# Moving 46 columns of the samples' spectral transform into the main tiles, and the merge-gate weights behind the last activation load

## The chip, the cores and the metric

The kernel runs on all eight NeuronCores of one Trainium2 chip. Each core takes one prompt (8192 tokens) and two samples (4096 tokens each), with its own copy of the weights, and no core talks to another. The metric is the device time in microseconds of the slowest core.

## The reference, cut to what matters

One encoder layer, then a final RMSNorm. D_MODEL is 1024, and the combined projection has 5888 columns.

```
h = rmsnorm(x, g_norm);  z = h @ w_in
u_f, gate_f, qkv_na, gate_na, q_ca, gate_ca, g_merge = split(z)      # 384, 384, 1152, 384, 256, 256, 3072
y_f  = (real(fft2(u_f over positions and 96 channels, 4 groups)) * silu(gate_f)) @ w_f_out
y_na = (neighbourhood_attention(q, k, v, rpb) * silu(gate_na)) @ w_na_out
y_ca = (attention into 256 memory tokens * silu(gate_ca)) @ w_ca_out
merged = sum_b sigmoid(g_merge_b) * y_b
y = rmsnorm(x + merged @ w_out, g_final)
```

The Fourier branch needs every position of a sequence before its first output exists. So it is computed ahead of everything that reads it, from x alone.

## The kernel before, in words

**Spectral stage** (`pe_spectral`, `act_spectral`, `dve_spectral`, `pool_spectral`, `sp_spectral`). A sequence is seen as a grid of rows by 64 columns c. Column c of the prompt is one tile of 128 rows; column c of both samples together is another. Two neighbouring columns are a pair: `NPAIR` is 67 (32 of the prompt, 3 of the memory tokens, 32 of the samples), so there are 134 tiles, u. For each pair SP loads 1 MB of x (`x_load`, L674; a ring of four). ACT squares it (L508), GpSimd makes the reciprocal root (L660, L662), DVE casts x to bf16 (L553) and scales a 128x128 DFT table by that root (L559). TensorE multiplies the x tile by the table (`pe_T`, L373: 8 matmuls of 128 columns into two banks), DVE evicts both halves (`dve_H`, L572), and TensorE multiplies by the projected Fourier weights Wp (`pe_proj`, L383: 8 matmuls of 392 columns). ACT evicts the result (L515) and stores it to `gd` in DRAM (`g_store`, L491, on ACT's queue).

**Units.** The transform over c is done by 35 units, four frequencies each: 17 of the prompt (J = 0 to 16), 9 of each sample (J = 17 to 34). A unit loads a slice of `gd` (`g_load`, L692, on SP's queue, ring GC of two), runs up to 16 matmuls of 196 columns against the twiddle table Rt (`pe_unit2`, L430), is evicted by ACT and DVE in natural and in mirrored order (L451, L453), and is stored to `yn` and `ym` (`y_store`, L477, on ACT's queue). The prompt's units run inside the spectral stage, one behind every third tile from tile 78 on (`TILE_OF`). The samples' 18 units run behind it, inside the first four steps of the main loop (`PRO`, L824 on), and need all 128 columns of the samples first.

**Weights.** GpSimd's queue loads the float32 weights and casts them on the way. `pool_weights` (L633) loads Win, the 5504 columns of w_in without the Fourier ones, in 16 halves of a 128-row block, one behind every third pair. 3072 of these columns are the merge gates. The branch weights Wf, Wn, Wc (L666) and Wo (L1173) lie where Rt lay, so they wait for the units.

**Main loop** (`pe_main` and its likes). 128 tiles of 128 tokens, i = -4 to 128, software-pipelined: step i projects k and v of tile i + 4, does q, scores and gates of tile i + 1, the three gated branches of tile i (six pieces u: `pe_gate`, 8 matmuls of 512 columns each, then `pe_branch`), and the output projection of tile i - 1 (`pe_out`, L821). All transposes are DMA transposes on SP's queue, which runs its list in order. SP's list in step i (`sp_main`, L1217) is: mT (merged of tile i - 1), hT (normalized x of tile i + 4), the load of xe, abT (attention outputs of tile i), four or eight small loads of the Fourier output, the load of xl (the residual x of tile i, into `XL[i % 2]`), and FT. The finished y of tile i - 2 is stored from the same `XL[i % 2]` by GpSimd at the end of step i - 1 (L1183).

Banks 4 to 7 hold the scores; banks 4 and 7 are free between the exponentials of score pieces 0 to 7 and the next scores.

Of the kernel before, what the change touches and what calls it, by code (L numbers as in the profile page):

```python
# [11 lines left out]
D = 1024  # L12
# [4 lines left out]
SCRATCH = 8192  # L17
BASE = 8320
# [9 lines left out]
def _consts():  # L28
# [21 lines left out]
    rt[:, :65, 1, 0], rt[:, :65, 1, 1] = np.sin(th), np.cos(th)  # L50
    order = list(range(0, 33, 2)) + list(range(1, 33, 2))
# [69 lines left out]
NPAIR, NTILE = 67, 134  # L121
# [13 lines left out]
def _mpos(J, i):  # L135
    return (2 - (J - 1) % 3) * 4 if i == 0 else (2 - J % 3) * 4 + 4 - i


def _mirrored(J, half):
    kind, b, j = UNITS[J]  # L140
    H = KINDS[kind]['H']
    out = []
    for kk in range(2):
        i = 2 * kk + half
        if i < len(_k1s(J)) and 0 < 4 * j + i < H - 1:
            out.append((kk, _mpos(J, i)))
    if len(out) == 2 and out[0][1] != out[1][1] + 2:
        return [out[:1], out[1:]]
    return [out] if out else []


def _has_mirror(J):
    return len(_k1s(J)) == 4


T_EV = [[1 + len(_mirrored(J, h)) if len(_k1s(J)) > h else 0 for h in range(2)] for J in range(len(UNITS))]
# [4 lines left out]
N_GC = [sum(1 + (len(_k1s(k)) > 1) for k in range(J + 1) if k % 2 == J % 2) for J in range(len(UNITS))]  # L161
N_YM = [sum(_has_mirror(k) for k in range(J) if k % 3 == J % 3) for J in range(len(UNITS))]
TILE_OF = {78 + 3 * J: J for J in range(17)}
TILE_OF_J = [78 + 3 * J for J in range(17)]
PRO = {-4: range(17, 22), -3: range(22, 27), -2: range(27, 31), -1: range(31, 35)}
NU = len(UNITS)
SEQ_LH = ((128, 65), (64, 33), (64, 33))
N_YB = [sum(4 if k < 64 else 8 for k in range(n + 1) if k % 2 == n % 2) for n in range(NT_ALL)]
GST = [sum(w % 3 == r for w in range(32)) for r in range(3)]
GST_ALL = [sum(w % 3 == r for w in range(64)) for r in range(3)]  # L170


def build_nc():
# [34 lines left out]
    with ExitStack() as es:  # L208
# [13 lines left out]
        o_L, o_T, o_M = 88064, 121856, 142336  # L222
        Win = [at('Win%d' % k, 11008 * k, [128, 5504], BF16) for k in range(8)]
        Wo = at('Wo', o_L, [128, 8, D], BF16)
        Wf = at('Wf', o_L + 17408, [128, 3, D], BF16)
        Wn = at('Wn', o_L + 23552, [128, 3, D], BF16)
        Wc = at('Wc', o_L + 29696, [128, 2, D], BF16)
# [14 lines left out]
        JK = ring('junk', [o_M + 40960, o_M + 75712], [128, D], BF16)  # L242
        F1S = ring('f1s', [o_M + 43008 + 256 * i for i in range(4)], [128, 128], BF16)
        HS = ring('hs', [o_M + 44032 + 2048 * i for i in range(2)], [128, 8, 128], BF16)
        Wp = at('Wp', o_M + 48128, [128, 8, 392], BF16)
        GS = ring('gs', [o_M + 54400 + 1568 * i for i in range(3)], [128, 2, 392], BF16)
        GC = ring('gc', [o_M + 59104 + 3136 * i for i in range(2)], [128, 2, 2, 392], BF16)
        YN = ring('yn', [o_M + 65376 + 1568 * i for i in range(2)], [128, 4, 196], BF16)
        YM = at('ym', o_M + 68512, [128, 12, 196], BF16)
        ident = at('ident', o_M + 73216, [128, 128], BF16)  # L250
        F1 = {k: at('f1_' + k, o_M + 73472 + 512 * i, [128, 128], F32) for i, k in enumerate('psm')}
        cs96 = at('cs96', o_M + 75008, [96, 98], BF16)
        Wf1 = at('Wf1', o_M + 59104, [128, 8, 384], BF16)
        WFT = ring('WfT', [o_M + 65376, o_M + 66400], [96, 4, 128], BF16)
        gn_t = at('gn_t', o_M + 75232, [128, 8], F32)
        gmm_t = at('gmm_t', o_M + 75264, [128, 8], F32)
        SA = ring('sa', [o_M + 75328 + 32 * i for i in range(4)], [128, 2], F32)
        SS = ring('ss', [o_M + o for o in (75232, 75264, 75296, 75488)], [128, 1], F32)
        SSF = ring('ssf', [o_M + 75520 + 32 * i for i in range(2)], [128, 1], F32)
        RDN = at('rdn', o_M + 75584, [128, 6], F32)  # L260
        RDC = at('rdc', o_M + 75616, [128, 6], F32)
# [25 lines left out]
        JF = at('jf', o_M + 71392, [128, D], BF16)  # L287
# [3 lines left out]
        mh = at('mh', o_M + 75648, [128, 2], F32)  # L291
        ep = at('ep', o_M + 75680, [128, 2], F32)
        THF = at('thf', o_M + 75712, [128, 384], F32)

        s_const, s_f1, s_gnb = sem('const_loaded'), sem('f1_loaded'), sem('gn_gf_loaded')
        s_id, s_wf1, s_wkv, s_win = sem('ident_loaded'), sem('wf1_loaded'), sem('wkv_loaded'), sem('win_loaded')
        s_rt = [sem('rt_loaded%d' % i) for i in range(2)]
        s_wl, s_wo = sem('branch_weights_loaded'), sem('wo_loaded')
# [8 lines left out]
        s_gc = [sem('g_loaded%d' % i) for i in range(2)]  # L307
        s_yn = [sem('y_natural_stored%d' % i) for i in range(2)]
# [13 lines left out]
        s_rc = sem('R_copied')  # L322
# [22 lines left out]
        TB = lambda J: (6, 7) if J < 17 or J % 2 == 0 else (0, 1)  # L345
# [57 lines left out]
        def pe_unit2(pe, J):  # L403
# [6 lines left out]
            if J == 17:  # L410
                pe.wait_ge(s_rc, 16)
                pe.wait_ge(a_ht, 2 * NTILE)
            pe.wait_ge(s_gc[J % 2], 16 * N_GC[J])
            done = J if J <= 17 else J - 1
            W(pe, t_ea, T_A[done])
            W(pe, t_ed, T_D[done])
            for kk in range(2):
                for s_ in range(2):
                    for ri in range(2):
                        for p in range(2):  # L420
                            i = 2 * kk + p
                            if i >= len(k1s):
                                continue
                            k1 = k1s[i]
                            both = 0 < k1 < H - 1
                            if s_ and not both:
                                continue
                            m = k1 // 2
                            sl = m if kind == 's' else (m // 2 if m % 2 == 0 else 17 + m // 2)
                            mm = pe.matmul(bk[TB(J)[p]][:, kk * 196:kk * 196 + 196], lhsT=Rt[64 * p:64 * p + 64, sl, 2 * ri + s_, :, :].rearrange("c d k -> c (d k)"), rhs=GC[J % 2][64 * p:64 * p + 64, kk, s_, 196 * ri:196 * ri + 196], start=(s_ == 0 and ri == 0), stop=(ri == 1 and (s_ == 1 or not both)))  # L430
                            if ri == 1 and (s_ == 1 or not both) and i + 2 >= len(k1s):
                                mm.then_inc(t_pb[p], 1)
# [22 lines left out]
        def evict_unit2(en, which, J):  # L455
# [6 lines left out]
            W(en, s_yn[J % 2], 16 * (J // 2))  # L462
            src = bk[TB(J)[half]][:, 0:392].rearrange("p (k c) -> p k c", k=2)
            evict(en, which, YN[J % 2][:, half:half + 2 * n - 1:2, :], src[:, 0:n, :])
            W(en, s_ym[J % 3], 16 * N_YM[J])
            if half == 0 and J >= 1:
                W(en, s_ym[(J - 1) % 3], 16 * N_YM[J - 1])
            for run in _mirrored(J, half):
                i0, lo = run[0][0], run[-1][1]
                if len(run) == 2:  # L470
                    evict(en, which, YM[:, lo:lo + 3:2, :][:, ::-1, :], src)
                else:
                    evict(en, which, YM[:, lo, :], src[:, i0, :])

        def y_store(act, J):  # L477
            kind, bb, j = UNITS[J]
            n = len(_k1s(J))
            act.wait_ge(t_ea, T_A[J + 1])  # L480
            W(act, t_ed, T_D[J + 1])
            sq = 0 if kind == 'p' else 1 + bb
# [848 lines left out]
```

## Time and profile before

| | us |
|---|---|
| median of 3 runs | 4295.25 |
| the three runs | 4216.15, 4347.66, 4295.25 |
| the profiled execution | 4224.52 |
| its span, slowest core (6) | 4223.0 |
| spans of the eight cores | 4204.4 to 4223.0 |
| mean granted TensorE clock | 0.978 to 0.980 of full |

A profile shows one execution on its slowest core. PE is TensorE's matmuls, PEld its weight loads, SPq the DMAs that SP issues. The duration of a group of matmuls has its pipeline's tail in it; from the start of one group to the start of the next is what it costs when groups follow without a gap.

### The profile page before, as it was taken

Reading aid. Unit: us, or ns where it says so; the run is one execution under the profiler, and the core shown is the slowest. Engines: PE = TensorE matmul, PEld = TensorE weight load, DVE = VectorE, ACT = ScalarE, POOL = GpSimd, SP = SyncE. Lnnn points to the kernel's source line nnn. Section 1 sums busy time; section 2 is a strip of 40 time slices with the busy share of each in tenths; the row PEclk is TensorE's granted clock in tenths of the full one; section 3 lists DMA queues with packets and bytes.
Section 4 is the critical chain, followed back from the end, with each engine's and each line's share of the span. In section 5 each row is a group of like instructions: output and inputs, shape, how many; then the busy total and the mean of one; then the engine's idle time right before and its main releaser. Section 6 shows DMA issues by size and latency. Waiting matters only on the chain.

```text
span 4223.0 us, 102478 instructions; the slowest of 8 cores (4204.4 to 4223.0 us)
## 1 busy us (share of the span) xinstructions
PE 3958.7 (94%) x34880; PEld 2341.5 (55%) x34880; DVE 2548.6 (60%) x4653; ACT 1880.5 (45%) x3807; POOL 324.8 (8%) x560
## 2 busy tenths in 40 slices
PE   5666469999999999999999999999999999999998
PEld 3344345555555555555555555555555555555554
DVE  5667436566666666665666566666666665666665
ACT  4445334444444444444444444444444444444443
POOL 2222100000000000000000000000000000000000
PEclk9889779999999999999999999999999999999999
DMA  8999853343333334333333333334333433333332
GB/s 218 248 245 285 223 135 81 85 95 91 83 87 95 89 80 92 95 85 82 94 92 82 89 95 89 80 91 95 89 79 94 97 83 84 95 89 82 90 82 59
DMA packets 561365, 456.59 MB, mean 108 GB/s; under 512 B 460384, under 2 KB 497440, under 8 KB 552224
## 3 DMA queue, kind: packets, MB, share of 16 engines
q1 hardware_dynamic: 516096, 337.47, 34.1%
q0 software_dynamic: 25904, 86.86, 7.5%
q10 hardware_dynamic: 18864, 25.70, 1.7%
q8 instruction: 300, 4.92, 0.5%
q14 instruction: 201, 1.65, 0.1%
HBM read 274.34 MB, written 93.59 MB: 87 GB/s over the span
## 4 chain that ended last, share of the span: by engine, by line
PE 86%; DMA 9%; issue 2%; DVE 2%; ACT 1%; POOL 1%; SPq 1%; ACTq 0%; DVEq 0%; POOLq 0%
PE ps L766 46%; PE ps L772 11%; PE ps L793 10%; PE ps L821 10%; PE ps L803 3%; PE ps L933 3%; DMA gc<-gd_p 2%; DMA gd_p<-gs 2%; PE ps L383 1%; DMA rs<-c_rt 1%; DMA yn<-yn 1%; PE ps L845 1%; PE ps L816 1%; DMA ym<-ym 1%; DMA Wf<-w_in 1%
## 5 line engine op out<-in xcount | busy, mean ns | idle before, releaser
L766 PE MATMUL ps<-Win,hT 128*128 128x512 bf16 (+2 forms) x10240 | 2089.2, 353 | 5.6 <-DVE xl L1138 4.5
L766 PEld LDWEIGHTS ps<-Win,hT 128*128 128x128 bf16 x10240 | 953.9, 98 | 842.4 <-issue 33.5
L1053 DVE SCALAR_TENSOR_TENSOR tr<-tr,ps 128x512 f32<-128x512 f32 x512 | 351.9, 687 | 684.2 <-PE ps L793 510.9
L772 PE MATMUL ps<-hT,Win 128*128 128x128 bf16 x8192 | 505.2, 220 | 11.1 <-ACT yn L451 11.1
L772 PEld LDWEIGHTS ps<-hT,Win 128*128 128x128 bf16 x8192 | 475.5, 98 | 42.6 <-issue 12.6
L821 PE MATMUL ps<-Wo,mT 128*128 128x512 bf16 x2048 | 487.2, 381 | 6.7 <-DMA mT<-mrg 5.7
L952 ACT ACTIVATE tr<-ps 128x512 f32<-128x512 f32 x512 | 307.0, 600 | 152.1 <-PE ps L766 149.6
L952 ACT ACTIVATE ta<-ps 128x512 f32<-128x512 f32 x256 | 153.2, 599 | 444.4 <-PE ps L766 444.4
L821 PEld LDWEIGHTS ps<-Wo,mT 128*128 128x128 bf16 x2048 | 200.8, 98 | 251.3 <-issue 11.4
L1003 ACT ACTIVATE Pn<-ps 128x512 bf16<-128x512 f32 x512 | 260.0, 588 | 8.7 <-PE ps L803 8.7
L1053 DVE SCALAR_TENSOR_TENSOR ta<-ta,ps 128x512 f32<-128x512 f32 x256 | 174.7, 682 | 119.7 <-ACT ta L952 119.1
L1030 ACT ACTIVATE thf<-ps 128x384 f32<-128x384 f32 x128 | 62.9, 491 | 408.1 <-PE ps L766 408.1
L1075 DVE TENSOR_TENSOR Pn<-Pn,Tful 128x768 bf16<-128x768 bf16 x396 | 207.5, 553 | 60.7 <-ACT Pn L1021 43.7
L383 PE MATMUL ps<-Wp,hs 128*128 128x392 bf16 x1024 | 205.1, 346 | 37.8 <-DVE hs L572 27.5
L1008 ACT ACTIVATE kT<-ps 128x384 bf16<-128x384 f32 x128 | 62.9, 491 | 352.2 <-PE ps L772 350.5
L1062 DVE TENSOR_TENSOR mrg<-ta,tr 128x512 bf16<-128x512 f32 x256 | 177.2, 692 | 63.8 <-DVE tr L1053 63.8
L793 PE MATMUL ps<-Wn,abT 128*128 128x512 bf16 x768 | 207.5, 379 | 1.2 <-DMA abT<-ab 1.1
L793 PE MATMUL ps<-Wf,FT 128*128 128x512 bf16 x768 | 207.5, 379 | 0.9 <-DMA FT<-fb 0.9
L1178 POOL TENSOR_TENSOR ss<-ss,mh 128x1 f32<-128x1 f32 x124 | 69.3, 559 | 1764.0 <-DVE ss L1079 1764.0
L1058 DVE TENSOR_TENSOR ta<-ta,tr 128x512 f32<-128x512 f32 x256 | 177.2, 692 | 26.7
L1147 DVE SCALAR_TENSOR_TENSOR thf<-thf,ps 128x384 f32<-128x384 f32 x128 | 70.9, 554 | 173.9 <-ACT thf L1030 173.9
L572 DVE CAST hs<-ps 128x512 bf16<-128x512 f32 x256 | 163.9, 680 | 7.3 <-PE ps L373 7.3
(115 smaller groups left out, 4474.1 us busy)
## 6 DMA issues: line engine op xcount, KB each, us to landing
xl<-xp SPq DMA_DIRECT2D x66, 512.0 KB, 3.4
x<-xp SPq DMA_DIRECT2D x32, 1024.0 KB, 15.2
x<-xs SPq DMA_DIRECT2D x32, 1024.0 KB, 15.3
yp<-xl POOLq DMA_DIRECT2D x64, 512.0 KB, 3.5
xe<-xs SPq DMA_DIRECT2D x64, 512.0 KB, 3.7
xl<-xs SPq DMA_DIRECT2D x64, 512.0 KB, 3.9
ys<-xl POOLq DMA_DIRECT2D x64, 512.0 KB, 3.3
xe<-xp SPq DMA_DIRECT2D x61, 512.0 KB, 3.8
```

The lines of the kernel that those rows point to most:

```text
L383: mm = pe.matmul(bk[4 + a % 2][:, 0:392], lhsT=HS[u % 2][:, k, :], rhs=Wp[:, k, :], start=(k == 0), stop=(k == 7))
L572: dve.tensor_copy(out=HS[u % 2][:, 4 * h:4 * h + 4, :], in_=src).then_inc(a_ht, 1)
L766: mm = pe.matmul(bk[bank][:, 0:n_], lhsT=h[:, k, :], rhs=Win[k][:, col:col + n_], start=(k == 0), stop=(k == 7))
L772: mm = pe.matmul(bk[bank][:, ch * 128:(ch + 1) * 128], lhsT=Win[k][:, col + ch * 128:col + (ch + 1) * 128], rhs=h[:, k, :], start=(k == 0) ...
L793: mm = pe.matmul(bk[BY], lhsT=a_[:, kc, :], rhs=w_[:, kc, half * 512:(half + 1) * 512], start=(kc == 0), stop=(kc == nkc - 1))
L821: mm = pe.matmul(bk[BX], lhsT=MTP[:, k, :], rhs=Wo[:, k, half * 512:(half + 1) * 512], start=(k == 0), stop=(k == 7))
L952: act.activation(out=dst, in_=bk[BG[u % 2]], func=AF.Tanh, scale=0.5).then_inc(m_t, 1)
L1003: act.activation(out=PN[:, par, 4 * ab:4 * ab + 4, :].rearrange("p u q -> p (u q)"), in_=bk[BS[par][ab]], func=AF.Exp, scale=0.125).then_i ...
L1053: dve.scalar_tensor_tensor(out=dst, in0=dst, scalar=1.0, in1=bk[BY], op0=ALU.add, op1=ALU.mult).then_inc(m_m, 1)
L1058: dve.tensor_tensor(out=TA[half], in0=TA[half], in1=TR[half], op=ALU.add).then_inc(m_a, 1)
L1062: dve.tensor_tensor(out=MG[:, half * 512:(half + 1) * 512], in0=TA[half], in1=TR[half], op=ALU.add).then_inc(m_a, 1)
L1075: dve.tensor_tensor(out=p4, in0=p4, in1=tab.rearrange("p (r h) j q -> p r h (j q)", r=2), op=ALU.mult).then_inc(m_p, 1)
```

## The change

- `NSP` is 9: only columns 0 to 17 of the samples are transformed in the spectral stage (`NPAIR` 44, 88 tiles). The other 46 (`NCM`) are transformed in main steps 0 to 45, one each.
- The prompt's units run one behind each of tiles 70 to 86. GC, YN and YM become rings of three.
- The samples' 18 units run in main steps 48 to 65, with their own buffers UG, UR, UY, UM.
- Win's first 2432 columns load in 8 pieces, at pairs 1, 6, ..., 36. The 3072 merge-gate columns load in six blocks of 512 (8 DMAs each): four at pairs 40 to 43, two between the branch weights behind the last prompt unit. `pe_gate` and `pe_branch` wait for their own block in tile 0.
- SP loads the moved column into `XL[i % 2]`, before that step's hT, xe and abT, and loads the residual x into it once DVE has cast it.
- The copy of half of Rt, which the samples' units needed, is gone. THF shares THN's place. The descriptor scratch of GpSimd's DMAs is halved. gf_t and gn_b load behind all of Tful. The six tables of Tful (loads EBS) come one a pair instead of one every second pair.

```diff
-NPAIR, NTILE = 67, 134
+NSP = 9
+NPAIR = 35 + NSP
+NTILE = 2 * NPAIR
+NCM = 64 - 2 * NSP
+UNIT_I0 = 48
-TILE_OF = {78 + 3 * J: J for J in range(17)}
-PRO = {-4: range(17, 22), -3: range(22, 27), -2: range(27, 31), -1: range(31, 35)}
+TILE_OF_J = [70 + J for J in range(17)]
+WIN_AT = {1 + 5 * k: k for k in range(8)}
+def _c_tile(i): return i if 0 <= i < NCM else None
+def _c_unit(i): return 17 + i - UNIT_I0 if UNIT_I0 <= i < UNIT_I0 + 18 else None
...
+        def gm_load(pool, u):
+            c = GM_OFF + 512 * u
+            for k in range(8):
+                pool.dma_start(out=Win[k][:, c:c + 512], in_=w_in[k * 128:(k + 1) * 128, 384 + c:384 + c + 512]).then_inc(s_gm[u], 16)
...
 # pe_main, step i, behind the projection of qca
+                if q is not None:
+                    pe.wait_ge(m_e, e_a(n, 3))
+                    pe.wait_ge(c_cb, q + 1)
+                    pe.wait_ge(c_f1, q + 1)
+                    for h in range(2):
+                        for c in range(4):
+                            mm = pe.matmul(bk[BS[h][h]][:, c * 128:(c + 1) * 128], lhsT=CX[:, ...], rhs=CF, start=True, stop=True)
+                        mm.then_inc(c_T, 1)
+                if J is not None:
+                    ...
+                    pe_unit_s(pe, J)
+                pe_gate(pe, i, 3)
+                if q is not None:
+                    pe.wait_ge(c_ht, 2 * q + 2)
+                    for k in range(8):
+                        mm = pe.matmul(bk[BS[1][1]][:, 0:392], lhsT=CH[:, k, :], rhs=Wp[:, k, :], ...)
+                    mm.then_inc(c_pj, 1)
+                pe_branch(pe, i, 3)
...
 # act_main: behind the four Exp of scores 0 to 7, ahead of tanh 2 / behind tanh 3
+                    act.wait_ge(c_x[q % 2], 16 * (q // 2 + 1))
+                    act.activation(out=CX, in_=XL[i % 2], func=AF.Square, ..., accum_out=CA[q % 2]).then_inc(c_sq, 1)
...
+                    act.wait_ge(c_pj, q + 1)
+                    act.activation(out=CG, in_=bk[BS[1][1]][:, 0:392], func=AF.Copy).then_inc(c_d, 1)
 # dve_main: behind unit 1 / behind unit 2 / behind the first residual half
+                    dve.wait_ge(c_sq, q + 1)
+                    dve.tensor_copy(out=CX, in_=XL[i % 2]).then_inc(c_cb, 1)
...
+                    dve.wait_ge(c_rs, q + 1)
+                    dve.tensor_scalar(out=CF, in0=F1['s'], scalar1=CA[q % 2], ...).then_inc(c_f1, 1)
...
+                    for h in range(2):
+                        dve.wait_ge(c_T, 2 * q + h + 1)
+                        dve.tensor_copy(out=CH[:, 4 * h:4 * h + 4, :], in_=bk[BS[h][h]]...).then_inc(c_ht, 1)
 # sp_main: behind mT, ahead of hT, xe and abT / at xl / behind xl
+                if q is not None:
+                    W(sp, m_out[i % 2], 16 * (i // 2))
+                    sp.dma_start(out=XL[i % 2], in_=xs_c[:, 2 * NSP + q, :]).then_inc(c_x[q % 2], 16)
...
+                    if q is not None:
+                        sp.wait_ge(c_cb, q + 1)
                     sp.dma_start(out=XL[i % 2], in_=rows_of([xp, xs[0], xs[1]], i)).then_inc(m_xl[i % 2], 16)
+                if q is not None:
+                    sp.wait_ge(c_d, q + 1)
+                    sp.dma_start(out=gd['s'][:, 2 * NSP + q, :], in_=CG).then_inc(c_gs, 16)
```

GpSimd adds eps and takes the power for the moved column (`c_ep`, `c_rs`) at the head of its step, and loads UR for a unit.

## Rows read from the trace of the kernel before

**Rows 1.** Busy time by stretch: engines in us, granted clock, DMA share, GB/s

```profile
30.00:257.00 227.00, 148.63 (x1171) 94.36 (x1169) 147.70 (x264) 111.06 (x224) 57.41 (x91) 0.92 0.97 248
283.00:475.00 192.00, 135.09 (x1129) 84.33 (x1128) 129.40 (x228) 99.92 (x202) 36.72 (x54) 0.90 0.94 271
475.00:595.00 120.00, 46.52 (x505) 35.80 (x506) 28.45 (x53) 29.32 (x67) 8.33 (x17) 0.63 0.75 175
1100.00:2600.00 1500.00, 1498.38 (x13316) 880.12 (x13315) 923.94 (x1693) 677.44 (x1371) 88.98 (x159) 1.00 0.37 89
```

**Rows 2.** Timeline of PE from the spectral stage's end to tile 0

```profile
470.98 3.07 PE L383 MATMUL ps<-Wp,hs 128*128 128x392 bf16 x16
552.78 0.86 PE L430 MATMUL ps<-gc,Rt 64*128 64x196 bf16 x16 [0.24 <-DVE ym L453]
578.30 2.72 PE L772 MATMUL ps<-hT,Win 128*128 128x128 bf16 x24 [11.10 <-ACT yn L451]
594.93 1.89 PE L766 MATMUL ps<-Win,hT 128*128 128x512 bf16 x8
```

**Rows 3.** Timeline of one steady tile: its PE work, and its end

```profile
1497.51 1.89 PE L766 MATMUL ps<-Win,hT 128*128 128x512 bf16 x8
1499.24 0.81 PE L793 MATMUL ps<-Wf,FT 128*128 128x512 bf16 x3
1500.13 1.50 PE L772 MATMUL ps<-hT,Win 128*128 128x128 bf16 x24
1501.47 1.89 PE L766 MATMUL ps<-Win,hT 128*128 128x512 bf16 x8
...
1508.04 0.81 PE L793 MATMUL ps<-Wn,abT 128*128 128x512 bf16 x3
...
1510.92 1.89 PE L766 MATMUL ps<-Win,hT 128*128 128x512 bf16 x8
...
1525.76 1.89 PE L766 MATMUL ps<-Win,hT 128*128 128x512 bf16 x8
```

**Rows 4.** Queues over 0 to 600 us: packets, MB written, share of 16 engines

```profile
q1 hardware_dynamic: 37467, 93.81, 54.4%
q0 software_dynamic: 7472, 19.75, 22.0%
```

**Rows 5.** The chain that ended last: the memory tokens' last products

```profile
257.99 3.44 PE ps L395 x16
```

**Rows 6.** DMA issues of the page: count, KB written, us to landing

```profile
gc<-gd_p SPq DMA_DIRECT2D x32, 196.0 KB, 14.9
gn_b<-gnb SPq DMA_DIRECT2D x1, 512.0 KB, 15.9
xe<-xp SPq DMA_DIRECT2D x61, 512.0 KB, 3.8
```

**Rows 7.** Timeline of SP: the main loop's first transposes, the last two

```profile
500.76 4.17 SPq L1222 DMA_TRANSPOSE hT<-xq  x2
```

**Rows 8.** Timeline of that tile: SP's and GpSimd's DMAs, ACT and DVE

```profile
1498.47 0.58 POOL L1183 DMA_DIRECT2D yp<-xl  x1 [3.18 <-DVE xl L1158]
1503.47 1.20 SPq L1247 DMA_TRANSPOSE abT<-ab  x1
1505.03 2.03 ACT L1003 ACTIVATE Pn<-ps 128x512 bf16<-128x512 f32 x4
```

**Rows 9.** By tile: count, duration ns min/median/max, first and last start

```profile
L508 ACT ACTIVATE junk<-x x48: 1040/1056/1072, 301.7 to 464.1; 128x1024 bf16<-128x1024 f32 x48
L553 DVE CAST xb<-x x67: 1210/1215/1227, 8.7 to 465.2; 128x2048 bf16<-128x2048 f32 x67
...
L572 DVE CAST hs<-ps x256: 669/680/692, 34.7 to 471.6; 128x512 bf16<-128x512 f32 x128
```

**Rows 10.** By tile, us to landing: the y store (yp), then abT

```profile
DMA to landing us min/median/max: 3.1/3.4/5.3
...
DMA to landing us min/median/max: 2.5/3.1/5.1
```

More of the change, by code:

```diff
@@ L132, in _k1s, with _mir_rows @@
     return list(range(4 * j, min(4 * j + 4, H)))
-def _mpos(J, i):
-    return (2 - (J - 1) % 3) * 4 if i == 0 else (2 - J % 3) * 4 + 4 - i
-def _mirrored(J, half):
+def _mir_rows(J):
     kind, b, j = UNITS[J]
[L141 to L156, printed above, removed]
+    return 0 if len(_k1s(J)) < 4 else (3 if j == 0 else 4)
+T_EV = [[(1 + (_mir_rows(J) > 0)) if len(_k1s(J)) > h else 0 for h in range(2)] for J in range(len(UNITS))]
+N_YS = [sum(J % 3 == r for J in range(17)) for r in range(3)]
+N_YMS = [sum(J % 3 == r for J in range(16)) for r in range(3)]
 T_A = [sum(T_EV[k][0] for k in range(J)) for J in range(len(UNITS) + 1)]
@@ L169, with _c_tile, _c_unit @@
 GST = [sum(w % 3 == r for w in range(32)) for r in range(3)]
-GST_ALL = [sum(w % 3 == r for w in range(64)) for r in range(3)]
+GST_ALL = [sum(w % 3 == r for w in range(32 + NSP)) for r in range(3)]
+WIN_AT = {1 + 5 * k: k for k in range(8)}
+def _c_tile(i):
+    return i if 0 <= i < NCM else None
+def _c_unit(i):
+    return 17 + i - UNIT_I0 if UNIT_I0 <= i < UNIT_I0 + 18 else None
 def build_nc():
@@ L254, in build_nc @@
[L254 to L261, printed above, removed]
+        GS = ring('gs', [o_M + 48128 + 1568 * i for i in range(3)], [128, 2, 392], BF16)
@@ L817, in pe_mem_score, with pe_unit_s @@
             return mm
+        def pe_unit_s(pe, J):
+            n = len(_k1s(J))
+            for kk in range(2):
+                for s_ in range(2):
+                    for ri in range(2):
+                        for p in range(2):
+                            i = 2 * kk + p
+                            if i >= n:
+                                continue
+                            k1 = _k1s(J)[i]
+                            both = 0 < k1 < 32
+                            if s_ and not both:
+                                continue
+                            mm = pe.matmul(bk[BS[p][p]][:, kk * 196:kk * 196 + 196], lhsT=UR[64 * p:64 * p + 64, kk, 2 * ri + s_, :, :].rearrange("c d k -> c (d k)"), rhs=UG[64 * p:64 * p + 64, kk, s_, 196 * ri:196 * ri + 196], start=(s_ == 0 and ri == 0), stop=(ri == 1 and (s_ == 1 or not both)))
+            mm.then_inc(u_pe, 1)
         def pe_out(pe, i, half):
```

358 lines of the change are left out of this document (224 added, 134 removed).

## The prediction, made blind

> **What bounds the kernel now.** First the busy time by stretch [rows 1]. There are three regimes. From 30 to 475 us the 16 DMA engines are 94 to 97% busy while PE is busy some two thirds of the time: this stage is bound by what it moves. From 475 to 595 us nothing is near its limit (DMA 0.75, granted clock 0.63): a chain of latencies. From 600 us on PE is busy 1498.4 of 1500 us at a granted clock of 1.00, the 2.4 GHz level: the main tiles are bound by TensorE. The timeline shows the edges [rows 2]: the last spectral products start at 470.98 and are over at 474; TensorE then runs the 18 units of the samples one by one with stalls between them, waits 11 us for their last evictions at 578.30 and starts tile 0's first gate at 594.93. The steady tile [rows 3] goes from 1497.51 to 1525.76: 28.25 us, with no gap on PE. So 595 us of prologue and 3628 us behind it make the span of 4223.0. The change takes work out of a stage where TensorE is half idle and puts it into one where TensorE has no time to spare. It pays only because the stage that it leaves isn't bound by TensorE.
>
> **Part 1, the first 35 pairs.** They keep all their work but some of the weights. In the changed kernel 7 pieces of Win (2432 columns) are loaded by pair 34, where before 12 of 16 (2752 columns) were. A piece is 128 rows of float32: 1.245 MB now, 1.409 before. So 16.9 MB becomes 8.7, 8.2 MB less. What a MB costs follows from the queues [rows 4]: SP's queue moved 93.81 MB in 54.4% of 600 us, 0.29 MB/us; GpSimd's wrote 19.75 MB in bf16, read twice that, in 22.0%, 0.30 MB/us of what is read. 8.2 MB at 0.30 is 27 us, as the engines are 97% busy here. The memory tokens' last products start at 257.99 and end at 261 [rows 5]; pair 35 can then begin at 234. If only half of that is a true bound, it is 247.
>
> **Part 2, pairs 35 to 43 with all 17 prompt units.** What must move: five loads of x (the others are ahead) 5.2 MB, G stores 1.8, slices of G for the units 33 x 0.2 = 6.6, unit results about 6.6, Tful's tables 3.2, the last Win piece 1.2, the first x of the main loop 1.6. That is 26 MB, 91 us at 0.29. Two of the four blocks of merge gates (2.1 MB each) also fall in, 14 us: 105. The other way round: a unit's load is issued three tiles ahead into a ring of three and lands 14.9 us later [rows 6]; with some 2.5 us of unit and eviction a tile comes every 5.8 us, 17 of them 99 us. Both agree on about 105, so the stage ends at 339 instead of 474. With engines alone as the bound (about 4 us a tile) it would be 72 us, with all four gate blocks and 18 us loads 140.
>
> **Part 3, from there to tile 0.** Before: 121 us, with the 18 units. They go. What is late next is the chain that was hidden behind them: gf_t and gn_b are now issued behind the last table of Tful, at the stage's end, and gn_b takes 15.9 us to land [rows 6]. Then four powers on GpSimd and the first normalized x (5 us), four DMA transposes (20 us; SP was done issuing them at 504.93 [rows 7], 31 us after the spectral stage, and the first waited some 10 us of this for its x), and from tile -1's first projection to tile 0's gate 16.6 us (578.30 to 594.93, [rows 2]). With hops 61 us, so tile 0's gate starts at 400. The merge gates' last blocks, Wf, Wn, Wc and Wo are 12.6 MB to read behind the last unit, 42 us at 0.30, and with the queue's start some 20 us after the stage's end they land at about 400 as well. Only block 0 and Wf are needed at once, Wo a tile later. I take that as hidden; if not, it costs up to 30 us. **Prologue: 595 to 400, 195 us saved, bounds 165 and 220.**
>
> **Part 4, 46 main tiles with a column.** TensorE's own time comes from starts in the steady tile [rows 3]. 24 matmuls of 128 columns take from 1500.13 to 1501.47, 0.056 us each; 8 of 512 columns from 1497.51 to 1499.24, 0.216 each, so 392 columns about 0.165. 8 x 0.056 + 8 x 0.165 = 1.77 us a tile, **46 x 1.77 = 81 us**, all of it on the path.
>
> Stalls, place by place. ACT's four Exp end at 1507.06 [rows 8]; the new square (1.06 us [rows 9] and 0.2 for reading its sum) ends at 1508.3, GpSimd's two operations at 1509.4, DVE has then the cast (0.6, half of the 1.215 for a pair) and unit 2 behind it (two operations of 0.7, as soon as branch 2 is there, to 1510.45) and scales the table by 1510.75. PE comes to the new products at 1510.92, where gate 3 stood [rows 3]. It just fits; 0.1 us. DVE's first residual half then moves by 0.4, and the two evictions of 0.68 [rows 9] end near 1512.9; gate 3 (1.73 us) covers them until 1513.1. The copy of G by ACT (0.5 us) lies beside branch 3 and four scores (1.05 us). DVE has 2.4 us more a tile and was busy 924 of 1500 us, ACT 1.75 us more and was busy 677: both have room.
>
> SP's list is the tight place. The moved column's load waits for the store of y from the same buffer. That store is issued at 1498.47 [rows 8] and lands 3.4 us later [rows 10]: 1501.9. Queued behind this wait are hT, xe and abT. hT, issued at once before, goes at 1502.3; xe at 1503.7; abT at 1504.3 to 1504.5 instead of 1503.47. abT lands 3.1 us after its issue in the median, 5.1 at most [rows 10], and now two loads of 512 KB (3.8 us each when alone, [rows 6]) were issued within 2.4 us ahead of it. TensorE needs abT at 1508.04. With 3.1 there is slack of 0.5; with 4.2, 0.5 us is lost; with 5.1, 1.5. I take 0.5, nearest to the rows with something in front: **46 x 0.6 = 28 us** of stalls in all, bounds 0 and 70.
>
> The Trainium skill bears on this step (DMA: Bandwidth & Descriptors, Queues, rings and completion order): the DMAs of one issuing queue share one ring on each DMA engine, and their descriptors are consumed in ring order. By that rule abT can't move before both loads are read, and the load of xe (its 3.8 us from 1503.7) would hold it to about 1508.5. By the median row alone the stall would be nothing.
>
> **Part 5, 18 main tiles with a unit.** 16 matmuls of 196 columns lie within 0.86 us at full clock [rows 2], 16 x 0.85 + 2 x 0.5 = 15 us. Their loads are one or two steps ahead and wait for nothing late; their evictions (two operations of some 0.5 us on either engine) lie beside gate 3 and branch 3 (2.35 us). 0.2 us for what DVE's masks lose, 4 us. Bounds 10 and 40. The other 64 tiles don't change.
>
> **Sum.** 4223.0 - 195 + 81 + 28 + 19 = 4156, and 1.5 us more as device time: 4158, rounded to **4160**, against 4224.5 for the profiled execution, 1.6% faster. The three runs lie from 4216 to 4348, their median 1.7% above the profiled one. The sum is an execution like the profiled one; the top of the range leaves room for a median that lies above it as that of before does.
>
> **The rivals.**
>
> *SP's queue doesn't stall TensorE, and the prologue is short.* For it: the median landing of abT leaves 0.5 us, and the engines alone would do a spectral tile in 4 us. Then 215 us are saved and 81 + 15 + 5 paid: 4223 - 215 + 101 = 4109, 2.7% faster. Against it: the DMA engines stay full exactly there.
>
> *SP's queue stalls every one of the 46 tiles by more than it saves: slower than before.* One mechanism: the column's load waits for y's landing, and hT, xe and abT queue behind it; where the store lands after 5.3 us (its maximum, [rows 10]), abT is issued at 1506.3 and lands at 1510 or later, 2 to 3 us after 1508.04. With 195 saved and 100 paid in matmuls and units, it decides from 95 / 46 = 2.1 us a tile; at 3 us the time is 4223 - 195 + 100 + 138 = 4266, 1% slower. More than 2% slower needs 3.9 us a tile. Against it: the median landing is 3.4, not 5.3, and the DMA share of the tiles is only 0.37 [rows 1].
>
> *The gates' and branch weights arrive late.* The loads that moved behind the last x are 21 MB in all, 70 us at 0.30, on one queue with half the descriptor scratch. If GpSimd blocks in issuing them, the roots of pairs 41 to 43 and then tile 0 wait for it: 30 to 40 us more, 4190 to 4200. For it: in the full stage even one slice of G of 196 KB takes 14.9 us [rows 6]. Against it: tile 0 takes its blocks one by one.
>
> **How the numbers follow.** The forecast 0.48, no stall and a short prologue 0.34, weights late 0.10, SP's queue dearer than the gain 0.08. The forecast's own range is 4125 to 4200. The whole goes from 4095, between the forecast and the quick case, to 4260, for the dear cases and for a median above the profiled time. Two per cent is about what a measurement of this kernel can tell from no change. The forecast lies at 1.6% with some 35 us of doubt, so part of it counts as faster and nearly none of the quick case as the same: faster 0.37, within 2% 0.56, slower 0.07.
>
> **What would show it.** Right: tile 0's first gate at 380 to 430 us; the period of tiles 1 to 45 at 30.2 to 31.0 us, that of units' tiles at 29.2 to 29.5, all others at 28.25; the idle time before TensorE's first Wn product in the first 46 tiles put down to abT, about 0.5 us; DMA still over 0.9 busy up to 340 us. Wrong in part 2 or 3: tile 0 later than 430, with PE waiting for gc, ebs, gn_b or weights. Wrong in part 4: a period above 31.5, with the wait at L793 (abT) or at the new products (their scaled table). The forecast as a whole falls if the prologue saves less than 150 us or a column costs more than 3.5 us.

## The result, and the profile after

The changed kernel is slower: 4324.8 us in the median of four runs (4320.8 at the lowest) against 4256.8 (4216.2) for the kernel before, a ratio of **1.025, interval 1.022 to 1.028**. The forecast was 4160 us, range 4095 to 4260. In some executions one die, or both, ran at a lower granted clock; the ratios leave these out, and where such runs lift a kernel's median, its lowest time is given too. The profiled execution took 4326.42 us, its span is 4324.9 (core 5), against 4223.0 before.

First the edges of the prologue, in the timeline of PE (start, duration, line, operation, and in brackets the idle time before it and what ended it), which answers to [rows 2, 5]:

```profile
230.44 3.45 PE L415 MATMUL ps<-memT,Wkv 128*128 128x256 bf16 x16 [5.60 <-DVE vmt L590]
...
235.47 0.61 PE L393 MATMUL ps<-f1s,xb 128*128 128x128 bf16 x8
...
349.06 1.79 PE L403 MATMUL ps<-Wp,hs 128*128 128x392 bf16 x8
372.78 2.72 PE L781 MATMUL ps<-hT,Win 128*128 128x128 bf16 x24 [21.93 <-DMA hT<-xn]
...
394.94 1.50 PE L781 MATMUL ps<-hT,Win 128*128 128x128 bf16 x24
...
416.07 7.71 PE L775 MATMUL ps<-Win,hT 128*128 128x384 bf16 x32 [9.83 <-ACT Pn L1100]
...
424.34 1.89 PE L775 MATMUL ps<-Win,hT 128*128 128x512 bf16 x8
426.87 0.81 PE L806 MATMUL ps<-Wf,FT 128*128 128x512 bf16 x3 [0.63 <-DMA FT<-fb]
```

The memory tokens' last products with Wkv (`ps<-memT,Wkv`) start at 230.44 instead of 257.99 [rows 5], the spectral stage ends at 351 instead of 474, and tile 0's first gate starts at 424.34 instead of 594.93. So the prologue is 171 us shorter on the slowest core. The eight cores differ more than that suggests: tile 0's first Wf product starts at 581 to 598 us before and at 425 to 440 after, and in the mean of the cores it comes 158 us earlier. The slowest core of before was the latest of its eight there. The windows show the same stretches (engines in us with counts, granted clock, DMA share, GB/s), as [rows 1] did:

```profile
30.00:236.00 206.00, 148.26 (x1206) 96.75 (x1205) 150.88 (x270) 112.09 (x225) 63.02 (x86) 0.93 0.96 263
236.00:350.00 114.00, 61.64 (x526) 37.52 (x524) 53.89 (x95) 40.89 (x80) 24.83 (x47) 0.75 0.97 226
350.00:424.00 74.00, 29.78 (x243) 21.33 (x241) 12.74 (x22) 15.22 (x30) 16.28 (x33) 0.65 0.82 151
1100.00:1700.00 600.00, 560.19 (x4888) 332.51 (x4887) 355.69 (x656) 262.06 (x530) 53.82 (x92) 0.98 0.39 95
2600.00:4000.00 1400.00, 1398.33 (x12409) 820.37 (x12408) 860.54 (x1577) 633.65 (x1283) 82.77 (x148) 1.00 0.38 88
```

Behind tile 65 nothing has changed: PE is busy 1398.3 of 1400 us. In the tiles with a column it is idle 40 of 600 us, and the granted clock is 0.98 on average where it was 1.00. What that idle time waits for is in the list of PE's waits from 424 to 1899 us, and in the one from 1899 to 2560 us, where the units are (total, times, longest):

```profile
PE ps L806 <- DMA abT<-ab: 96.4, 43, 3.7
PE ps L921 <- DVE cf L1203: 1.1, 1, 1.1
```

```profile
PE ps L806 <- DMA abT<-ab: 29.8, 17, 3.5
```

One tile shows the place. This is SP's queue in tile 2, then PE's timeline of the same tile, whose first gate starts at 482.60:

```profile
487.08 0.33 SPq L1364 DMA_DIRECT2D xl<-xs  x1
487.56 1.22 SPq L1370 DMA_TRANSPOSE hT<-xn  x1
488.88 0.76 SPq L1295 DMA_DIRECT2D xe<-xp  x1
489.84 1.18 SPq L1377 DMA_TRANSPOSE abT<-ab  x1
```

```profile
491.41 1.89 PE L850 MATMUL ps<-Wo,mT 128*128 128x512 bf16 x8
495.44 0.81 PE L806 MATMUL ps<-Wn,abT 128*128 128x512 bf16 x3 [2.15 <-DMA abT<-ab]
496.09 4.02 PE L781 MATMUL ps<-hT,Win 128*128 128x128 bf16 x40
499.95 0.61 PE L921 MATMUL ps<-cf,cx 128*128 128x128 bf16 x8
```

abT is issued 7.24 us behind the first gate (5.96 before, [rows 3, 8]), and 2.76 us behind the column's load. Then it takes long to land. By the view of the tile abT, from 440 to 1900 us:

```profile
DMA to landing us min/median/max: 3.4/5.3/7.0
```

Before it was 2.5/3.1/5.1 [rows 10]. TensorE stands still for 2.15 us, and the 40 products behind the stall then take 3.86 us from their start to that of the next group. In tile 17, behind a wait of 1.47 us, they take 2.23. The windows say why: the stretch behind the stall, the same work in tile 17, and the whole of tiles 2, 5 and 6 (PE alone; after its count the granted clock, the DMA share, GB/s):

```profile
496.00:500.00 4.00, 4.00 (x43) 0.57 0.20 81
1004.00:1007.00 3.00, 3.00 (x48) 1.00 0.58 183
484.33:518.28 33.95, 31.80 (x269) 0.95 0.40 92
584.81:618.25 33.44, 30.19 (x270) 1.00 0.44 93
618.25:654.65 36.40, 32.97 (x270) 0.91 0.35 85
```

Most of that first stretch ran at the lower of the two levels, 1.2 GHz.

The periods of the tiles (from one tile's first Wf product to the next one's) were taken from the timeline of PE, and each was split into the waits for abT and the rest, which holds work and clock (other short waits, 0.02 us a tile, are left out of both):

```
tiles     before (mean)  after (mean)  of it abT's wait  the rest   least period
1 to 45       28.30         33.23            2.21          31.00       30.02
46, 47        28.3          28.25            0             28.25
48 to 65      28.27         31.11            1.48          29.61       28.63
66 to 123     28.31         28.30            0             28.30
```

The rest is 30.02 to 30.67 us in 26 of the 45 tiles (30.18 in most) and 31.46 to 33.05 in 19 (31.8 in most). The granted clock, tile by tile, is 1.00 in all of the 26, 0.95 in 15 of the 19 and 0.91 in the other four. The 19 all have one of the 25 longest waits for abT, 2.08 us or more. The rest is thus 0.8 us a tile above 30.2 in the mean: that is the lost clock. In the mean of the eight cores a tile takes 32.81 us, 2.01 of them abT's wait.

The account of the 101.9 us between the two spans: -170.8 for the prologue (Wf of tile 0 at 426.87 instead of 597.68), +81 for the columns' own matmuls (46 x 1.77), +99.5 for the waits (44 of them, 2.21 us a tile over the 45 tiles), +44 for 45 x (31.00 - 30.02), some 37 of it clock, +51 for the units (18 x 2.84), +1 for what tile 0 takes beyond its column. That makes 106; 2 of the 4 us over are the difference between the 28.25 of a clean tile and the mean of 28.30 before, and the stretch from the last tile's first Wf product to the end is 2.4 us shorter (37.2 against 39.7).

### The profile page after: what moved, and what is told of

The parts are those of the page before. It is cut to its first block, busy times and chain, and to the rows that moved or that the text cites. A ratio compares the mean times of both kernels' runs of the same rounds, so it can differ in the third digit from the quotient of the medians.

```text
span 4324.9 us, 102727 instructions; the slowest of 8 cores (4289.4 to 4324.9 us)
## 1 busy us (share of the span) xinstructions
PE 3994.0 (92%) x34880; PEld 2367.2 (55%) x34880; DVE 2551.7 (59%) x4676; ACT 1879.7 (43%) x3796; POOL 386.3 (9%) x664
## 4 chain that ended last, share of the span: by engine, by line
PE 70%; DMA 17%; DVE 4%; SPq 3%; issue 3%; ACT 1%; POOL 0%; DVEq 0%; ACTq 0%; POOLq 0%
PE ps L775 36%; PE ps L781 9%; PE ps L806 9%; DMA abT<-ab 8%; PE ps L850 7%; DMA yp<-xl 4%; PE ps L816 2%; PE ps L985 2%; DMA gc<-gd_p 1%; PE ps L932 1%; DVE xl L1245 1%; SPq L1370 1%; DMA gd_p<-gs 1%; PE ps L403 1%; DMA rs<-c_rt 1%
## 5 line engine op out<-in xcount | busy, mean ns | idle before, releaser
L781 PE MATMUL ps<-hT,Win 128*128 128x128 bf16 x8192 | 538.6, 228 | 29.8 <-DMA hT<-xn 21.9
L781 PEld LDWEIGHTS ps<-hT,Win 128*128 128x128 bf16 x8192 | 509.1, 103 | 66.2 <-issue 39.6
L1109 ACT ACTIVATE thn<-ps 128x384 f32<-128x384 f32 x128 | 62.9, 491 | 408.4 <-PE ps L775 408.4
L806 PEld LDWEIGHTS ps<-Wn,abT 128*128 128x128 bf16 x768 | 71.0, 98 | 229.5 <-issue 160.8
L1285 POOL TENSOR_TENSOR ssf<-ssf,mh 128x1 f32<-128x1 f32 x128 | 69.5, 543 | 1304.0 <-DVE ssf L1241 1304.0
L1234 DVE SCALAR_TENSOR_TENSOR thn<-thn,ps 128x384 f32<-128x384 f32 x128 | 70.9, 554 | 173.0 <-ACT thn L1109 173.0
```

Of the source, the lines that this page charges most:

```text
L781: mm = pe.matmul(bk[bank][:, ch * 128:(ch + 1) * 128], lhsT=Win[k][:, col + ch * 128:col + (ch + 1) * 128], rhs=h[:, k, :], start=(k == 0) ...
L806: mm = pe.matmul(bk[BY], lhsT=a_[:, kc, :], rhs=w_[:, kc, half * 512:(half + 1) * 512], start=(kc == 0), stop=(kc == nkc - 1))
```

## The experiments

The question was what held abT back: its place in SP's queue behind the store of y, or the bytes that are under way when it is issued, whoever issued them. The second was whether the clock's part of the loss belongs to the stall or to the columns.

**e1: the column's load on GpSimd's queue.** SP's list is then that of before.

```diff
 # sp_main
-                if q is not None:
-                    W(sp, m_out[i % 2], 16 * (i // 2))
-                    sp.dma_start(out=XL[i % 2], in_=xs_c[:, 2 * NSP + q, :]).then_inc(c_x[q % 2], 16)
 # pool_main, head of the step
+                    if i == 0:
+                        pool.wait_ge(m_xn, 4)
+                    W(pool, m_out[i % 2], 16 * (i // 2))
+                    pool.dma_start(out=XL[i % 2], in_=xs_c[:, 2 * NSP + q, :]).then_inc(c_x[q % 2], 16)
```

> The moved column's load goes out on GpSimd's queue, with its wait for the y store, instead of SP's; nothing else changes. Theory Q (SP's list: the wait and the load's bytes stand ahead of hT, xe and abT in one queue) expects abT issued and landed as before the change (3.1 us, 3.5 at most in the median), no stall at the first Wn product, a period of 30.0 to 30.3 us in tiles 1 to 45 instead of 33.2, so some 135 us less than the changed kernel: 4185 to 4200. Theory T (traffic: any 512 KB more in flight on the shared DMA engines delays abT, whoever issues it) expects abT to land after 4.5 us or more still, a period over 31.5, and over 4245 us.

Measured: 4308.3 us, ratio 1.019 (1.016 to 1.023); tiles 1 to 45 at 32.42 us, PE's wait for abT 68.8 us in 40 waits up to 1900 us. One of its first tiles, GpSimd's queue, then SP's:

```profile
501.23 0.53 POOL L1273 DMA_DIRECT2D xl<-xs  x1 [3.74 <-DMA yp<-xl]
```

```profile
498.42 1.33 SPq L1371 DMA_TRANSPOSE hT<-xn  x1
499.86 0.51 SPq L1299 DMA_DIRECT2D xe<-xp  x1
501.87 1.19 SPq L1378 DMA_TRANSPOSE abT<-ab  x1
```

That tile's first gate starts at 495.91, so abT goes at +5.96, exactly as before. It is 0.6 us behind a load of 512 KB on another queue (0.9 in the median of tiles 1 to 45) and 2.0 behind xe, and its landing over the same tiles is no better than in the changed kernel:

```profile
DMA to landing us min/median/max: 2.6/5.5/9.5
```

So SP's order alone doesn't explain it: the kernel before has the same list with the same distances and 3.1 us, and the one load on the other queue makes it 5.5. The Trainium skill has the rule for this (DMA: Bandwidth & Descriptors, Issuing engines are not separate DMA queues): DMAs that different engines start run on the same 16 DMA engines and interleave. The trace agrees, with 5.5 us on the one queue and 5.3 on the other.

**e2: the column's load made small.** It stays in SP's list with its wait, but moves 64 of the 1024 channels.

```diff
-                    sp.dma_start(out=XL[i % 2], in_=xs_c[:, 2 * NSP + q, :]).then_inc(c_x[q % 2], 16)
+                    sp.dma_start(out=XL[i % 2][:, 0:64], in_=xs_c[:, 2 * NSP + q, 0:64]).then_inc(c_x[q % 2], 16)
```

> The column's load stays where it is on SP's queue, behind the same wait, but fetches 64 of the 1024 channels (the transform of the 46 moved columns is computed from leftovers; no instruction is missing). It parts the wait from the bytes. If the wait for y's landing alone is the cause, abT is still issued 0.9 us late and the period stays over 32 us, the time over 4280. If the bytes in the queue ahead of abT are, abT lands in 3.1 to 3.6 us and, issued 0.9 late, costs 0 to 0.4 us: a period of 30.0 to 30.6, the time 4185 to 4215. Theory T expects the same as the bytes.

Measured: 4270.6 us, ratio 1.010 (1.004 to 1.017); tiles 1 to 45 at 32.16 us, abT's landing 2.8/4.7/6.5, PE's wait for it 69.8 us in 43 waits. Without the column's bytes a third of the wait goes, two thirds stay. The moved columns' transform is not the right one in this run. What still stands close in front of abT is xe, 0.7 us ahead of it in the median instead of the 2.0 in the kernel before, because the wait for the store pushes the two together. So both bytes and the compressed list count.

**e3: the column's load and the units' loads behind abT.**

```diff
 # sp_main: both blocks removed ahead of hT, and
                     sp.dma_start_transpose(out=ABT, in_=AB).then_inc(m_abt, 16)
+                if J is not None:
+                    sp_unit_load(sp, J)
+                if q is not None:
+                    W(sp, m_out[i % 2], 16 * (i // 2))
+                    sp.dma_start(out=XL[i % 2], in_=xs_c[:, 2 * NSP + q, :]).then_inc(c_x[q % 2], 16)
```

> On SP's queue, but behind abT: the column's load in tiles 0 to 45 and the units' two loads in tiles 48 to 65. Theory Q expects the wait on abT to vanish in both. The column's x then lands some 1.5 us later than ACT could square it, and the chain square, root, table ends behind the point where TensorE wants it: a new stall of 1 to 1.8 us at the new products, period 31.0 to 31.8; unit tiles 29.3. In all 4195 to 4225. Theory T expects abT late as before (both loads of 512 KB are still in flight somewhere beside it), over 4270.

Measured: 4316.9 us at the lowest of two runs (median 4563.9, no ratio); tiles 1 to 45 at 33.17 us, with units 30.07. abT lands after 2.6/3.4/5.0 and its waits are gone, but there is another in their place:

```profile
PE ps L921 <- DVE cf L1203: 89.3, 44, 3.2
...
PE ps L806 <- DMA abT<-ab: 0.9, 2, 0.4
```

The column's load now comes too late for its own products: 2.0 us a tile, and 0.9 us of clock behind these waits. The load has a narrow place, ahead of which abT suffers and behind which the column does.

**e4: e1 and the units' loads behind abT.** The edit is that of e1, and `sp_unit_load(sp, J)` behind abT as in e3.

> As e1, and the units' two loads of G stand behind abT on SP's queue. Theory Q expects 30.0 to 30.3 us for tiles 1 to 45 and 29.0 to 29.4 for the unit tiles (31.1 in the changed kernel): 4150 to 4170, which is 1.2 to 1.7% faster than the kernel before. Theory T expects over 4225.

Measured: 4296.3 us, ratio 1.015 (1.012 to 1.019); tiles with a unit 29.98 us instead of 31.27 in e1, those with a column 32.66. So the units' loads, which stood ahead of abT, were 1.3 us of the 3.0 that a unit costs in e1.

**e5: xe behind abT instead, in every step, and the units' loads too.** The column's load keeps its place and its wait.

```diff
-                if J is not None:
-                    sp_unit_load(sp, J)
...
-                if 4 <= f + 1 < NT_ALL:
-                    sp_xe(sp, f + 1)
...
                     sp.dma_start_transpose(out=ABT, in_=AB).then_inc(m_abt, 16)
+                if J is not None:
+                    sp_unit_load(sp, J)
+                if 4 <= f + 1 < NT_ALL:
+                    sp_xe(sp, f + 1)
```

> The changed kernel with xe (every step) and the units' loads moved behind abT on SP's queue; the column's load stays ahead, with its wait. Theory B (abT waits for the bytes of 512 KB loads started within some 2 us ahead of it, on any queue; one such load fits, two don't) expects abT, with only one load ahead, to land in 3.1 to 3.7 us: wait at the first Wn product under 0.3 us a tile, period 30.0 to 30.5 in tiles 1 to 45, 29.0 to 29.4 in unit tiles, 4150 to 4190 in all. Theory W (the position behind the y store's landing, and hT behind it, are what costs, with the column's load alone) expects a period over 31.5 still, and over 4240.

Measured: 4193.4 us in the median, 4186.0 at the lowest, ratio **0.992 (0.990 to 0.994)**: faster than both kernels. Tiles 1 to 45 take 30.77 us, those with a unit 29.13. SP's queue and PE in tile 2 (first gate at 496.15), and abT's landing:

```profile
500.60 0.33 SPq L1364 DMA_DIRECT2D xl<-xs  x1
501.09 1.22 SPq L1368 DMA_TRANSPOSE hT<-xn  x1
502.50 1.21 SPq L1373 DMA_TRANSPOSE abT<-ab  x1
503.81 0.51 SPq L1295 DMA_DIRECT2D xe<-xp  x1
```

```profile
DMA to landing us min/median/max: 2.6/4.1/5.7
```

```profile
PE ps L806 <- DMA abT<-ab: 25.7, 29, 1.8
```

abT goes at +6.35 with one load 1.9 us in front of it, and the wait falls from 96.4 to 25.7 us. Theory B had the direction and missed the size: it expected a landing of 3.1 to 3.7 and a period of 30.0 to 30.5. Split as above, the mean tile is 0.57 of wait and a rest of 30.17, and no tile has a rest above 30.6: with the long waits the lost clock is gone as well (1.00 over the whole of each of the 45 tiles), although nothing was done to it. That settles the second question. The clock's share was a result of the stall and no cost of the columns.

**e6: the kernel before with xe close ahead of abT.** The same bytes, the same list, only the distance.

```diff
-                if 4 <= f + 1 < NT_ALL:
+                if i < 0 and 4 <= f + 1 < NT_ALL:
                     sp_xe(sp, f + 1)
...
                     sp.wait_ge(m_abc, i + 1)
+                    if 4 <= f + 1 < NT_ALL:
+                        sp_xe(sp, f + 1)
```

> The kernel before, with one thing changed: xe's load is issued right ahead of abT (behind the wait for the attention outputs) instead of 2.1 us ahead. Same bytes, same order, no column, no unit. Theory B expects abT's landing to go from 3.1 to 4.5 us or more, and with abT issued 0.5 us later a wait of 0.5 to 1 us a tile at the first Wn product: a period of 28.8 to 29.6 and 60 to 150 us more. Were it only the amount of traffic, nothing would change.

Measured: 4273.5 us at the lowest of two runs (median 4485.5, no ratio), its slowest span 4272.0 against 4223.0; the tiles at 28.6 to 29.4 us instead of 28.3. abT, 0.45 us behind xe, lands 4.0 us after its issue in the median instead of 3.1. It is also issued 0.45 us later (+6.42 instead of +5.97), and PE waits for it where it hardly ever did:

```profile
PE ps L793 <- DMA abT<-ab: 10.1, 15, 1.5
```

Landing and cost both stay below what theory B expected (4.5 us or more, and 60 us or more). But they do change, with the same bytes moved, so it is not the mere amount of traffic.

**e9: the kernel before with xe behind abT,** the control for e5.

```diff
-                if 4 <= f + 1 < NT_ALL:
-                    sp_xe(sp, f + 1)
...
                     sp.dma_start_transpose(out=ABT, in_=AB).then_inc(m_abt, 16)
+                if 4 <= f + 1 < NT_ALL:
+                    sp_xe(sp, f + 1)
```

> The kernel before, with only the load of xe moved behind abT on SP's queue: the control for e5. Theory B (bytes ahead of abT cost only where abT was already on the edge): abT lands a little earlier (2.9 to 3.1 us instead of 3.1 in the median), but the kernel before has no wait for abT in its main tiles, so tiles 1 to 45 stay at 28.25 to 28.35 us and the ratio to the kernel before is 0.998 to 1.003. Rival C (the gain of e5 over the kernel before came from xe's new place alone, and would be had without the change): 0.99 or below. Rival D (xe issued later comes too late for the normalization of the next tile): tiles of 28.5 or more, 1.005 to 1.02.

Measured: 4217.9 us at the lowest, 4221.1 in the profiled execution (median of six 4326.4, no ratio), beside 4222.1 at the lowest of the kernel before on the same chip. Tiles stay at 28.31 us, and abT lands after 2.6 us in the median. It buys nothing, since nothing waited there. So e5's 0.8% comes from the change once its stall is taken out, not from xe's new place alone.

**e10: e5 with the column's load on GpSimd's queue.** The edit is e1's and e5's together. In the tile shown SP has only hT in front of abT, and the column's load goes out 0.6 us ahead on the other queue.

> e5 with the column's load (and its wait for the store of y) on GpSimd's queue: nothing but hT stands ahead of abT in SP's list, and the column's load is issued some 2 us ahead of abT on the other queue. Theory B (what counts are bytes being moved when abT is issued, on whichever queue): abT lands after 3.8 to 4.5 us as in e5 (4.1), tiles 1 to 45 at 30.6 to 31.0, ratio 0.988 to 0.995. Rival R (a ring of one queue alone is what holds abT back, and e1 waited only for xe): abT lands after 3.1 to 3.4 us, tiles 1 to 45 at 30.2 or less, ratio 0.982 to 0.988. Rival G (a load of GpSimd's queue is dearer for abT than one of SP's): 4.8 us or more, tiles of 31.3 or more, ratio 0.997 or above.

Measured: 4219.7 us in the median, 4208.6 at the lowest, ratio 0.997 (0.996 to 0.998); tiles 1 to 45 at 31.14 us. GpSimd's queue, SP's queue, and abT's landing:

```profile
502.75 0.53 POOL L1273 DMA_DIRECT2D xl<-xs  x1 [3.78 <-DMA yp<-xl]
```

```profile
503.35 1.19 SPq L1374 DMA_TRANSPOSE abT<-ab  x1
```

```profile
DMA to landing us min/median/max: 2.6/4.6/6.3
```

With nothing but hT ahead of it in its own queue abT still takes 4.6 us, not the 3.1 to 3.4 of the rival R. The expectation took the load to be 2 us ahead; it is 0.6 here and 0.8 in the median, and the landing lies between the two expected for B and G, while the ratio is the one expected for G. Whether a load of GpSimd's queue is dearer than one of SP's at the same distance stays open. GpSimd waits 3.8 us for the store of y and issues the load later than SP did, so the column is late as well: PE waits 24.5 us in 15 waits for its scaled table, and 14.8 for abT.

**e7: e5 with the merge gates' columns in Win's first pieces,** as 8 loads of the whole 5504 columns (`Win[k][:, GM_OFF:]` beside `Win[k][:, 0:GM_OFF]`), without `gm_load` and its waits; no block of the gates loads behind the last x any more.

> As e5, but the merge gates' columns load with the other columns, in one DMA more for each of the 8 pieces (pairs 1 to 36), not behind the last x: that part of the change is undone. If the late gates are free (the bytes are bound to the same engines either way), tile 0 starts within 10 us of e5's, and the time is the same. If they lie in the way of the stage's tail (unit loads at 17 us and more, the transposes issued over 18 us, the load of xe at 24 us), the first 35 pairs take 35 us longer and the rest of the prologue 40 to 60 us less: 5 to 25 us faster than e5.

Measured: 4188.3 us, ratio 0.992 (0.990 to 0.993), the same as e5. The stage ends later (371 us instead of 365) and the way from there to tile 0's first Wf product is shorter (it starts at 437.0 instead of 440.4; the cores of one execution differ by up to 18 us in this). Loading the gates' weights last neither costs nor brings a time that can be measured here. But the run shows what those loads do to a transfer beside them: the load of xe ahead of tile 0 lands 24.3 us after its issue in e5 (issued at 403.1) and 3.8 us after it here (issued at 416.0). Of these 20 us 7.5 go where SP comes to this load 31.7 us behind its first transpose instead of 24.2, and 6 in the stage's later end.

**e8: e5 with 32 columns moved instead of 46** (`NSP = 16`, with the gates' blocks at the last four pairs again).

> As e5, with NSP 16: 32 columns moved instead of 46, 14 more (7 pairs) in the spectral stage. A column costs 1.77 us in a main tile if abT doesn't wait, and some 2.5 us (5 us a pair of DMA at full engines) in the spectral stage: 10 us slower than e5, -5 to +25. If a moved column still costs 3 us or more in its tile, it is faster than e5.

Measured: 4184.1 us, ratio 0.991 (0.989 to 0.993), the same as e5 within the intervals. 14 columns more in the spectral stage put tile 0's first Wf product at 464.94 instead of 440.41, 1.75 us a column. In a main tile a column costs 2.5 us in e5 (30.77 - 28.30), of which 1.77 are its matmuls. So even without the stall the last columns moved bring nothing.

## Why the prediction was wrong

*Part 1* held: the memory tokens' products come 27.6 us earlier where 27 were forecast, for 8.2 MB less, with the DMA engines 97% busy. Pair 35 begins at 235.47 where 234 was foreseen.

*Part 2* was 12 us short: 351 instead of 339. TensorE waited 48.1 us in 8 waits for slices of G, and DMA was 0.97 busy, the bound that was named.

*Part 3* was 12 us short as well: 73 us instead of 61. The transposes were not the reason. SP issues the first at 365.97 and is done with the other three by 385.3, 19.4 us for the four where 20 were forecast:

```profile
367.41 17.92 SPq L1350 DMA_TRANSPOSE hT<-xq  x3
```

Up to tile -1's first projection at 394.94 the sum is right: 44 us behind the stage's end, 44 forecast. From there to tile 0's gate it takes 29.4 us instead of the 16.6 taken over from before. xe, issued at 389.93, landed after 24 us where it takes 4.8 before; ACT's square of it waited, the exponentials stand behind that square in ACT's order, and PE waited 9.8 us at 416.07. The prediction had counted Wo, Wc and the gates as landing in time for their own users, which they did; it had not counted what they do to the small transfers beside them, DMA being 0.82 busy in this stretch. e7 shows it, where the same load landed after 3.8 us. 195 was forecast for the prologue and 171 measured on the slowest cores, inside its bounds of 165 to 220; the mean of the eight cores is 158, outside them.

*Part 4's matmuls* were right: the shortest tile is 30.02 us, 28.25 + 1.77.

***Part 4's stall is the step that failed.*** "abT ... with 4.2, 0.5 us is lost ... I take 0.5": it was 2.21, and 3.2 with what follows it. Three things were mis-sized. The landing: 5.3 us in the median and 5.36 in the mean, longer than the maximum of before [rows 10], where 4.2 was taken; this is 1.2 of the missing 1.7. The issue came at +6.93 in the median but +7.40 in the mean (5.3 to 9.2) instead of the +6.8 to +7.0 foreseen, some 0.5. And the clock: the stall wasn't taken to cost anything beyond itself, but adds 0.8 us a tile. The row that could have told it was there. The landing of 3.1 us was measured with one load 2.1 us in front; the change puts two there, the nearer 1 us in front. The prediction saw the two loads, but took 4.2 from within the distribution of the old place, and the new place has another. Stalls and clock together are 144 us where 28 were forecast, above the upper bound of 70. The prediction had named this as the sign of being wrong in part 4, a period above 31.5 with the wait at abT. The ring order of the Trainium skill (DMA: Bandwidth & Descriptors, Queues, rings and completion order) was made to give 1508.5 for abT's landing, 4.0 to 4.2 us behind its issue, which is the value that the forecast took from the rows, and falls short as well. Its price for xe was the 3.8 us of a load alone, and xe takes 5.4 us in these tiles. e1 and e10 show that the ring of one queue isn't the whole reason, since a load on another queue does nearly the same.

*Part 5:* the units' matmuls were right (29.13 us in e5 is 0.86 more than 28.27, forecast 1.05 with their stalls). "Their loads ... wait for nothing late" was true and beside the point: they stand ahead of abT, and abT waits for them. 51 us instead of 19.

*The sum:* prologue 24 us less gained, stalls and clock 117 more, units 32 more, less 4 in the other tiles and at the end: 169, from 4156 to 4324.9.

*The rivals.* "SP's queue stalls every one of the 46 tiles by more than it saves", at 0.08, was the case that came: its threshold of 2.1 us a tile was passed, with 3.2. Its mechanism was another, though. It wanted the store of y to land late, 5.3 us; that store lands after 3.1 us in the median (3.3 before, issue to landing of `yp<-xl` from 440 to 1900 us), and what came late was abT itself. Nor was its size the one measured: 3.2 us a tile gives 4275 by its own sum, and the 50 us up to 4324.9 are the prologue's and the units'. The weights were late in part 3 only, through the load beside them and not through GpSimd's issuing, worth 12 us, where 30 to 40 were given. The test for the new products' scaled table was right: 1.1 us in one wait over all 46 tiles. In e5, with the stall taken out, Part 4 costs 114 us (45 x 2.47 + 3) where 109 were forecast and the units 15 where 19 were; the span of 4191.9 is 36 above the 4156 of the sum, about the 38 us by which tile 0's gate (437.82) starts later than 400 there. So with the stall gone what is left of the miss is the prologue.

## What to carry to other kernels

A transfer's landing time belongs to its place: before a load is put ahead of a small, late-needed transfer, read how far in front of it the last load was issued when the row was taken, and price the new distance, on whichever queue. Order the list by what is needed first, not by what is ready first: moving one load of 512 KB, and the units' loads, behind the small transpose turned 1.025 into 0.992. And where TensorE runs without a gap, a stall can cost more than its length, so a forecast of many small stalls needs a term for the clock.

## What the runs showed of the hardware

The landing of the 128-row transpose abT goes by the loads in front of it when it is issued (medians on the slowest core, tiles 1 to 45; landings from 440 to 1900 us):

```
kernel            512 KB loads in front, us ahead of abT           landing, us
e9                none                                             2.6
before            xe 2.0                                           3.1
e3                xe 2.0                                           3.4
e7                column 1.9                                       3.4
e6                xe 0.45                                          4.0
e5                column 1.9                                       4.1
e10               column 0.8, on GpSimd's queue                    4.6
e2                xe 0.7, and 32 KB                                4.7
after             xe 0.9, column 2.7                               5.3
e1                column 0.9 on GpSimd's queue, xe 2.0             5.5
```

e5 and e7 have the same list and differ by 0.7 us, so a difference of that size between two lines says nothing; over all eight cores their medians are 3.7 and 3.5, and those of the last two lines 5.1 and 5.4.

The DMA engines are 0.39 busy on average in these tiles, so the share over a long window says nothing of it. By what mechanism a load slows the transpose, and from what distance on it no longer does, stays open.

Second, in a stream that otherwise has no gap, 19 of 45 tiles ran a stretch at the 1.2 GHz level behind their stall for abT, which cost 1.64 us in most (31.82 against 30.18) and 2.6 to 2.9 in four of them. In the same kernel other tiles with stalls as long kept the full clock (tile 5: wait 3.25, rest 30.19, granted clock 1.00). What decides between them stays open. The clock fell only in tiles where TensorE had stood idle, and in none of e5's, which wait 1.8 us at most. This agrees with the Trainium skill (TensorE: Matmul & The Clock Gate, Part 1: The HAM clock gate): there the throttled state is the default and activity lifts it.
